# Real matmuls in place of pacing matmuls at four stage joints of a decoder step

### What does this kernel compute?

```python
def hybrid_layer(x, c, ...):
    mod = silu(c) @ w_ada + b_ada                       # shift, scale, gate
    u = rms_norm(x, norm_g) * (1 + scale) + shift
    q_a, kv_a, k_rope, z_mla, conv..., rwkv..., g_merge = split(u @ w_in)
    q = rms_norm(q_a, q_norm_g) @ w_q_b                 # part of q is roped
    o_lat = attention(q, kv_a, k_rope)                  # prompt: causal; sample: 8192 cached keys
    o_mla = (o_lat @ w_uv) * silu(z_mla)
    o_conv = short_convolution(...); o_rw = rwkv7_recurrence(...)
    merged = (sigmoid(g0) * (o_mla @ w_mla_out) + sigmoid(g1) * (o_conv @ w_conv_out)
              + sigmoid(g2) * (o_rw @ w_rwkv_out))
    return x + gate * (merged @ w_out)
```

### What was edited?

At four places pacing matmuls make way for matmuls of the stage that follows. At the end of `start`, two of the three token groups of the first chunk of `project_mla` are multiplied row by row as the rows of u are modulated. In the lift, the first four products of the merge (twelve matmuls) stand between the small steps; their gates and `o_side` are loaded in the last groups of the decode stage, and the sigmoid of these gates moves into the lift. At the recurrence's end, two of the six query-rope products of prompt attention are made. In the output tail of the first layer, two of the three groups of the next layer's first chunk are multiplied, and ScalarE's shifts of u and the root of the last group change their order. The banks of these products pass from one stage to the next.

```diff
 # end of start
-                for step in range(4):
-                    pe.wait_ge(modulated, 4 * (N_ADA // 2 - 1) + step + 1)
-                    keep_pace(pe, s, small, 1)
+                s.stream.wait(pe, 0)
+                for k in range(KD):
+                    pe.wait_ge(prompt_done, min(k + 1, KD - 1))
+                    pe.wait_ge(pair_done, k // 2 + 1)
+                    for g in range(2):
+                        t0, m = OUT_GROUPS[g]
+                        pe.matmul(next_banks[g][:, 0:m], s.stream.w(0, k), s.u[:, k, t0:t0 + m], start=(k == 0), stop=(k == KD - 1))
 # project_mla; OUT_GROUPS = ((704, 384), (192, 512), (0, 192)), begun = 2
-                pr.multiply(pe, s, QA2)
-                pr.multiply_halves(pe, s, ROPE_CHUNK)
+                first = s.stream.first["mla", l]
+                s.stream.wait(pe, first)
+                for g in range(begun, NG):
+                    t0, m = OUT_GROUPS[g]
+                    for k in range(KD):
+                        mm = pe.matmul(nbanks[g][:, 0:m], s.stream.w(first, k), s.u[:, k, t0:t0 + m], start=(k == 0), stop=(k == KD - 1))
+                    mm.then_inc(first_done, 1)
+                pr.multiply_halves(pe, s, 0)
 # recurrence's end
-                pe.wait_ge(gates.emptied, len(gates.jobs) - 1)
-                keep_pace(pe, s, gates.banks[len(gates.jobs) % 2], 2)
-                pe.wait_ge(gates.emptied, len(gates.jobs))
-                keep_pace(pe, s, gates.banks[len(gates.jobs) % 2], 9)
+                for n in range(2):
+                    pe.wait_ge(gates.emptied, len(gates.jobs) - 1 + n)
+                    rope_queries(pe, s, l, n, ring_banks[n])
 # prompt attention
-                for p in parts + pieces[:BEHIND]:
+                for p in parts[2:] + pieces[:BEHIND]:
                     prologue(0, *p)
 # decode attention, DMA queue
+                sp.wait_ge(valued, 2 * (last_page + 1))
+                sp.dma_start(first_gates, gates_of(s, 0)).then_inc(early_in, 16)
+                sp.dma_start(s.o_side[:], s.o_side_dram.rearrange("k p n -> p k n")).then_inc(early_in, 16)
+                sp.wait_ge(early_in, 32)
 # lift, TensorE (four such places) and ScalarE
-                keep_pace(pe, s, pace, 2)
+                merge_product(pe, s, l, 0, Y[0])
...
+                for br in range(3):
+                    act.activation(first_gates[:, br, :], first_gates[:, br, :], ACT.Sigmoid)
 # output tail, TensorE
-                keep_pace(pe, s, pace, 3)
+                s.stream.wait(pe, s.stream.first["mla", l + 1])
+                pe.wait_ge(shifted, KD)
+                pe.wait_ge(samples, 3)
+                next_chunk(0)
                 sums(2)
-                keep_pace(pe, s, pace, 2)
-                pe.wait_ge(rooted, 3)
-                keep_pace(pe, s, pace, 2)
-                pe.wait_ge(inverted, 6)
-                keep_pace(pe, s, pace, 2)
-                for k in (3, 6, KD):
-                    pe.wait_ge(scaled, 2 * KD + k)
-                    keep_pace(pe, s, pace, 2)
+                pe.wait_ge(shifted, 2 * KD)
+                next_chunk(1)
+                pe.wait_ge(scaled, 3 * KD)
+                keep_pace(pe, s, pace, 1)
 # output tail, ScalarE
                 square(2 * KD + 5)
+                shift(1, range(0, 3))
                 square(2 * KD + 6)
+                shift(1, range(3, 5))
                 square(2 * KD + 7)
-                shift(1, range(KD))
+                shift(1, range(5, KD - 1))
                 root(2)
+                shift(1, range(KD - 1, KD))
                 shift(2, range(KD))
```

More of the change, by code:

```diff
@@ L26 @@
 KEYS = PAGE // ROWS
+BRANCHES = [(4, 0), (2, 4), (2, 6)]
 GROUP = P // ROWS
@@ L355, in start @@
         ada = Modulation(ph, s, [(0, n + part) for n in range(N_ADA // 2) for part in (0, N_ADA // 2)], bufs, ph.sb("rows", [P, 2, Modulation.WC]))
-        small, rb = ph.bank("small"), [ph.bank(f"rb{i}") for i in range(2)]
+        small, rb = ph.bank("small"), list(next_banks)
         xb = [[ph.bank(f"x{i}") for i in range(2)], rb]
@@ L474, in modulate_prompt @@
                     act.wait_ge(modulated, 4 * (k // 2 + 1))
-                    act.activation(s.u[:, k, 0:SEQ], s.u[:, k, 0:SEQ], ACT.Identity, scale=s.gain[0][:, k, 0:1], bias=s.mod[0][:, k, 0:1])
+                    act.activation(s.u[:, k, 0:SEQ], s.u[:, k, 0:SEQ], ACT.Identity, scale=s.gain[0][:, k, 0:1], bias=s.mod[0][:, k, 0:1]).then_inc(prompt_done, 1)
                 ada.copy_act(act, 0)
@@ L889, in project_mla @@
         apart = ph.sb("apart", [P, KD, P])
-        nbanks = [ph.bank(f"n{g}") for g in range(NG)]
+        nbanks = list(first_banks) + [ph.bank("n2")]
+        begun = 2
         pair = PairProjection(ph, s, u_sums, "mla", l, (2, 4, 6, 8), [ph.bank(f"p{i}") for i in range(3)], s.o_side[:].rearrange("p k t -> p (k t)"))
@@ L901, in _ @@
                 s.stream.load_apart(sp, pair.first + 3, apart[:])
-                pr.load_behind(sp, QA2)
-                sp.wait_ge(pr.multiplied, NG * N_SINGLE)
+                sp.wait_ge(first_done, NG - begun)
+                s.stream.load(sp, s.stream.first["mla", l] + s.stream.NW)
+                sp.wait_ge(pr.multiplied, NG)
                 s.stream.load(sp, pair.first + 5)
@@ L914, in token_sums @@
                     pe.wait_ge(added, (1, 3)[i])
+                    if not i:
+                        pe.wait_ge(first_kept, NG)
                     if i:
@@ L950, in _ @@
                 act.wait_ge(eps_set, 1)
-                for g, (t0, m) in enumerate(THIRDS):
+                for g, (t0, m) in enumerate(OUT_GROUPS):
                     to = s.cq[:, 2, t0:t0 + m]
-                    pr.empty(act, QA2, g, to, ACT.Copy)
-                    act.wait_ge(pr.emptied, g + 1)
+                    if g >= begun:
+                        act.wait_ge(first_done, g - begun + 1)
+                    act.activation(to, nbanks[g][:, 0:m], ACT.Copy).then_inc(first_kept, 1)
+                    act.wait_ge(first_kept, g + 1)
                     act.activation(sq[:, 2, t0:t0 + m], to, ACT.Square).then_inc(squared, 1)
                 for g, (h0, m) in enumerate(HALF_THIRDS):
-                    act.wait_ge(pr.multiplied, NG * ROPE_CHUNK + g + 1)
+                    act.wait_ge(pr.multiplied, g + 1)
                     for half in range(2):
                         op = act.activation(kraw[64:128, half * HALF_T + h0:half * HALF_T + h0 + m],
-                                            pr.bank(ROPE_CHUNK, g)[64 * half:64 * half + 64, 0:m], ACT.Copy)
+                                            pr.bank(0, g)[64 * half:64 * half + 64, 0:m], ACT.Copy)
                     op.then_inc(pr.emptied, 1)
@@ L1813, in keep_row, with rope_queries, recurrences @@
         dve.tensor_copy(self.rows[:, 2 * q:2 * q + 2].rearrange("i b h j -> i (b h j)"), bank[0:64, :]).then_inc(kept, 1)
-def recurrences(nc, s, l, raw, raw_s, state, state_s, wa, wa_in, rows, rows_in):
+def rope_queries(pe, s, l, n, bank):
+    part, g = divmod(n, NG)
+    t0, m = THIRDS[g]
+    c = s.stream.first["attn", l]
+    s.stream.wait(pe, c)
+    for k in range(3):
+        mm = pe.matmul(bank[:, 0:m], s.stream.w(c, 3 * part + k), s.cq[:, k, t0:t0 + m], start=(k == 0), stop=(k == 2))
+    return mm
+def recurrences(nc, s, l, raw, raw_s, state, state_s, wa, wa_in, rows, rows_in, ring_banks):
     N, L, HD, NP = RB, CHUNK, R_HEAD, SEQ // RB
@@ L1887, in recurrences @@
         sample = SampleRecurrence(ph, s, raw_s, state_s, wa, rows, tiles)
-        gates = GateFiller(ph, s, l, [ph.bank(f"gate_bank{i}") for i in range(2)], [sample.E, E])
+        gates = GateFiller(ph, s, l, ring_banks, [sample.E, E])
         sample.banks(gates, T0, T1, A0, A1, half(Q, 0), half(Q, 1))
@@ L2375, in rwkv, with prompt_attention @@
         free_sums()
-        recurrences(nc, s, l, raw_p, raw_s, state_p, state_s, wa, wa_in, rows, rows_in)
-def prompt_attention(nc, s, l, q_lat, q_pe, pages):
+        R = ring_banks()
+        recurrences(nc, s, l, raw_p, raw_s, state_p, state_s, wa, wa_in, rows, rows_in, R)
+    return R
+def prompt_attention(nc, s, l, q_lat, q_pe, pages, R):
     NT, NP = SEQ // P, HEADS // 2
@@ L2431, in _ @@
                 sp.dma_start(s.o_side_dram[2:4].rearrange("k p n -> p k n"), s.o_rw).then_inc(o_side_out, 16)
-                sp.wait_ge(ring_written, slot[(0, "rope", 2 * NG - 1)] + 1)
+                sp.wait_ge(ring_written, written((0, "rope", 2 * NG - 1)))
                 stream.load(sp, first + stream.NW)
@@ L2458, in prologue @@
                     if what == "rope":
[L2459 to L2463, removed]
+                        mm = rope_queries(pe, s, l, n, bank)
                     elif what == "q":
@@ L2757, in decode_attention @@
         probs_turned, probs_copied, valued = (ph.sem(n) for n in ("probs_turned", "probs_copied", "valued"))
-        merged, summed = ph.sem("merged"), ph.sem("summed")
```

(77 more changed lines are left out.)

82 lines of the change are left out of this document (42 added, 40 removed).

### Where does the old version spend its time?

The page is one execution under the profiler, slowest core; times in us unless marked ns, Lnnn a source line. Parts: engine busy times, 40 slices in busy tenths (PEclk is TensorE's granted clock), DMA queues, the critical chain, the costliest instruction groups (busy, mean ns, idle before and its releaser), DMA issues. The chain is left out here.

```text
span 3337.4 us, 68717 instructions
## 1 busy us (share of the span) xinstructions
PE 3263.9 (98%) x29517; PEld 2344.6 (70%) x29517; DVE 1989.9 (60%) x3892; ACT 943.2 (28%) x2025; POOL 146.4 (4%) x168
## 2 busy tenths in 40 slices
PE   8999999999999999999999999999999999999999
PEld 5887875656666677766978878766666666777678
DVE  5545346566456687744865553466664567786565
ACT  4101012333256422221122010133332564222201
POOL 1000000000000122100000000000000001221000
PEclk8999999999999899999999999999999998999999
DMA  8122211111220377576121222111112204774531
GB/s 260 32 54 73 72 52 45 51 45 49 68 59 17 127 274 268 216 251 239 57 79 38 54 67 68 55 51 45 49 51 64 60 11 172 272 271 169 204 138 54
DMA packets 252275, 357.19 MB, mean 107 GB/s; under 512 B 47203, under 2 KB 221597, under 8 KB 243398
## 3 DMA queue, kind: packets, MB, share of 16 engines
q1 hardware_dynamic: 220166, 184.94, 18.5%
q0 software_dynamic: 15168, 151.07, 12.3%
q10 hardware_dynamic: 16640, 16.78, 1.5%
HBM read 302.17 MB, written 48.35 MB: 105 GB/s over the span
## 5 line engine op out<-in xcount | busy, mean ns | idle before, releaser
L1434 PE MATMUL rwkv_gate_bank<-u,stream_ring 128*128 128x364 f32 (+1 forms) x1728 | 612.3, 486 | 2.5 <-PEq L1305 2.5
L1434 PEld LDWEIGHTS rwkv_gate_bank<-u,stream_ring 128*128 128x128 f32 x1728 | 303.3, 189 | 149.8 <-issue 8.0
L2851 PE MATMUL dec_s_bank<-u,att_q_rows 32*64 32x256 f32 x8192 | 245.0, 386 | 0.0
L2851 PEld LDWEIGHTS dec_s_bank<-u,att_q_rows 32*64 32x64 f32 x8192 | 189.1, 134 | 37.4 <-issue 13.4
L2908 ACT ACTIVATE page_probs<-dec_s_bank,dec_minus_top 128x1024 f32<-128x1024 f32 x64 | 71.3, 1114 | 337.1 <-DVE dec_minus_top L2945 337.1
L2942 DVE TENSOR_REDUCE dec_group_top<-dec_s_bank 128x1 f32<-128x1024 f32 x64 | 78.3, 1224 | 125.7 <-PE dec_s_bank L2851 125.7
L2502 PE MATMUL attn_s<-u 96*128 96x512 f32 (+3 forms) x384 | 146.2, 490 | 6.2 <-issue 3.4
L3177 DVE TENSOR_TENSOR merge_prod<-merge_sig,merge_y 128x364 f32<-128x364 f32 (+1 forms) x144 | 76.2, 531 | 116.8 <-PE merge_y L3150 92.8
L3150 PE MATMUL merge_y<-o_mla,stream_ring 128*128 128x364 f32 (+1 forms) x384 | 125.5, 470 | 1.4 <-PEq L3019 1.4
L3150 PE MATMUL merge_y<-o_side,stream_ring 128*128 128x364 f32 (+1 forms) x384 | 124.9, 468 | 0.0
L2926 DVE STREAM_TRANSPOSE u<-dec_ckv 128x2048 f32<-128x2048 f32 x52 | 116.9, 2285 | 0.3 <-DMA dec_ckv<-in_cache_mla_ckv_dram,page_row 0.3
(11 more groups left out here) (734 smaller groups left out, 6510.5 us busy)
## 6 DMA issues: line engine op xcount, KB each, us to landing
stream_ring<-in_w_in_dram SPq DMA_DIRECT2D x96, 512.0 KB, 4.2
merge_sig<-gates_feature_major SPq DMA_DIRECT2D x16, 1632.0 KB, 7.5
u<-in_w_ada_dram ACTq DMA_DIRECT2D x16, 1024.0 KB, 14.3
gates_feature_major<-rwkv_gate_stage SPq DMA_DIRECT2D x72, 182.0 KB, 1.9
gates_feature_major<-rw_raw_p SPq DMA_DIRECT2D x24, 272.0 KB, 2.7
gates_feature_major<-rwkv_gate_stage SPq DMA_DIRECT2D x36, 180.0 KB, 2.0
start_ada<-in_w_ada_dram SPq DMA_DIRECT2D x6, 1024.0 KB, 13.5
x_feature_major<-o_mla SPq DMA_DIRECT2D x2, 2176.0 KB, 9.9
```

Of the source, the lines that this page charges most:

```text
L1434: mm = pe.matmul(self.banks[j % 2][:, 0:m], self.stream.w(self.first + n - self.early, k), self.s.u[:, k, t0:t0 + m], start=(k == 0), stop ...
L2851: mm = pe.matmul(S[64 * half:64 * half + NQ, 512 * i:512 * i + NK], q, keys, start=(cb == 0), stop=(cb == BLOCKS))
```

### What were the times without the change?

| what | value |
|---|---|
| median of three runs | 3340.2 us (3338.39 to 3342.57) |
| profiled execution: its own time, its span | 3339.65 us, 3337.4 us |
| TensorE busy, share of the span | 3263.9 us, 98% |
| VectorE, ScalarE busy | 60%, 28% |
| granted TensorE clock, mean; from 46 to 54 us; from 1700 to 1706 us | 0.989; 0.50; 0.52 |
| pacing matmuls: ends of the two recurrences, two lifts, output tail, start | 44, 32, 30 and 8 records |

### What happened to the run time?

Change in run time: -1.0%.

| what | before | after |
|---|---|---|
| median | 3340.07 us (3338.39 to 3342.57) | 3305.84 us (3304.57 to 3306.11) |
| ratio | | 0.9899, 95% interval 0.9887 to 0.9911 |
| profiled execution: its own time, its span | 3339.65 us, 3337.4 us | 3304.57 us, 3302.7 us |
| TensorE busy | 3263.9 us, 98% | 3234.5 us, 98% |
| granted clock, mean | 0.989 | 0.991 |

What follows compares the result with a forecast made beforehand. TensorE, busy 98% of the span, was taken to bound the kernel. Gains of 11.5 (tail), 9 (lifts), 8.5 (recurrences) and 1.5 us (start) sum to 30.5, taken as 29: 3311 us, range 3304 to 3321 us.

Steps and rivals of the forecast that it cites:

- The strongest rival inside one joint: Lift: the early loads and early sigmoid carry the gain; products put back return under 2 us, 3306 to 3308 us; no chance given.
- The output tail: End of first layer: 12.2 us of the next chunk go ahead of the joint, less a 0.5 us stall; gain 11.5 us.
- its wait for ScalarE's shifts: Output tail: the chunk's moved matmuls wait for ScalarE's shifts of u, perhaps 1 to 2 us.
- The stall behind the first chunk: After the output tail's joint: VectorE's sums and rotary key have 10 us of cover instead of 22; costs 0.5 us.
- The lifts: Lift and merge: 7.3 us of matmuls leave the merge, the lift grows about 3 us; gain 4.5 us per layer, 9 us.
- the buffer of the early loads: Decode stage's end: the last buffer the early loads need is free about 20 us ahead, so they should land in time.
- The recurrences' ends: Recurrence's end: two rope products of 1.82 us replace 4.91 us of pacing; gain 4.2 us per layer, 8.5 us.
- ScalarE's first evictions: Recurrence's end: ScalarE's first evictions come after the joint and cost 0.5 us.
- Start: End of start: chunk begins at 48.7 instead of 53.2 us at half clock, about 2 us less VectorE's stall; gain 1.5 us.
- small waits: Whole kernel: allowance for small waits not seen, lowering the summed gain from 30.5 to 29 us.
- The way to no gain: Output tail, lifts, decode ends: half clock without pacing and early loads give back 30 us or more, 3342 us; slower 0.03.

### Why was the prediction right, and where it was off?

**The main cause.** Useful matmuls now fill time in which TensorE paced or waited, and the stages that follow are shorter by them. Both traces were cut at matmuls that the change leaves alone; by these stretches the joints bring 29.6 us of the 34.7: 12.07 at the output tail, 4.77 and 4.01 at the lifts, 4.11 and 2.60 at the recurrences' ends, 2.85 at start, less 0.41 and 0.42 for VectorE after the first chunk. That it is the work moved in, and not the pacing taken out, is shown by the kernel before with the pacing merely removed: 3350.1 us, 10 us slower. The lengths of the stages say it too: from its last output product to the next stage the tail takes 14.6 us after 14.7, the lifts take 2.6 and 3.3 us more than before, and only the recurrences' ends are shorter, by 0.6 us each. The strongest rival inside one joint falls too: with the lifts' products back in the merge, but o_side and the gates still loaded early, 4.0 us came back in each layer and only 0.76 us stayed.

**The output tail** was forecast at 11.5 us, 12.2 of matmuls moved less 0.5 of stall. It gave 12.07 less 0.42, so 11.65. The tail ends as late after the last output product as it did (14.6 and 14.7 us): the chunk's 12.2 us went into pacing and waits, and its wait for ScalarE's shifts, forecast at 1 to 2 us, was 1.12. With this joint alone put back the kernel took 3318.4 us, 12.5 more, and the tail's stretch grew by 11.3. So 0.75 of the 12.07 us hang on the clock and not on the matmuls: the pacing of the kernel before ran there in part at half clock (0.52 from 1700 to 1706 us, behind a wait of 3.36 us) and ended at 1709.5, 2 us after ScalarE's last shift, so it held the stage open. What the new order of ScalarE's shifts is worth by itself was not tried.

**The stall behind the first chunk.** The prediction counted that VectorE's sums and the rotary key have 10 us of cover instead of 22, and cost 0.5 us. The timeline of VectorE in the changed kernel, layer 1, shows it: VectorE works without a pause from the joint on, and the row that the sixth pair product waits for ends at 81.77 us. The products ahead of it begin 1.83 us apart, so by that it would have begun at 81.58; it began at 81.92. The stretch grew by 0.41 us.

```profile
71.39 2.42 DVE L722 TENSOR_TENSOR u_sums<-u 128x2176 f32<-128x2176 f32 x1
73.73 0.69 DVE L804 TENSOR_TENSOR o_side<-stream_ring,mla_apart 128x512 f32<-128x512 f32 x1
...
79.49 1.28 DVE L1019 TENSOR_TENSOR kpe<-kpe,mla_swapped 32x1088 f32<-32x1088 f32 x1
80.79 0.44 DVE L816 TENSOR_TENSOR o_side<-o_side 128x272 f32<-128x272 f32 x1
81.33 0.44 DVE L821 TENSOR_TENSOR o_side<-o_side,mla_p 128x272 f32<-128x272 f32 x1
```

```profile
81.92 2.07 PE L786 MATMUL mla_p<-u_sums,o_side 128*128 128x272 f32 x8 [0.17 <-DVE o_side L821]
```

**The lifts** were forecast at 9 us and gave 8.78. The prediction gave both layers 4.5; only the first had waited for o_side (1.05 us where the second had 0.30), so it is 4.77 there and 4.01 in the second. One step of it was looser than it said: the buffer of the early loads was to be free 20 us ahead of the decode stage's end. They are issued at 1407.0 and 1407.4 us, 13 to 14 us ahead; the later one takes 12.9 us to land, which is 1420.3, and the last matmul of the decode stage ends at 1420.7. So they fit by some 0.4 us, and the lift begins as soon after that matmul as before (0.99 us). The issues of the changed kernel from 1400 to 1432 us (size, time to landing):

```profile
o_side<-o_side_feature_major SPq DMA_DIRECT2D x1, 2176.0 KB, 12.9
latents<-gates_feature_major SPq DMA_DIRECT2D x1, 1632.0 KB, 6.9
```

**The recurrences' ends** were forecast at 8.5 us and gave 6.7. The mechanism held: 4.1 us in the first layer. Its own terms, 4.91 us of pacing less 0.5 for ScalarE's first evictions, make 4.4 and not the 4.2 that it took; the wait behind the joint is 0.80 us where it was 0.30, so the evictions cost the 0.5 us that were counted. In the second layer the joint gave as much in a trace without a fall of the clock (4.08), but in the changed kernel's own trace the clock was at half for a few us early in that recurrence, which took 1.5 back. Windows of the changed kernel:

```profile
2150.00:2155.00 5.00, 4.78 (x89) 3.77 (x88) 3.81 (x8) 0.17 (x1) 0.00 (x0) 0.92 0.10 37
2155.00:2160.00 5.00, 5.00 (x72) 3.49 (x71) 2.58 (x8) 0.00 (x0) 0.00 (x0) 0.74 0.01 3
```

**Start** is the term that was mis-sized: forecast 1.5 us, measured 2.85 less 0.41, so 2.44, and with this joint alone put back its stretch grew by 2.74 us. The prediction left the first rows at half clock until about the time at which the clock had risen before. It rose sooner: 5.1 us after the last modulation matmul began, where it was 7.4, and 2.2 us less at half clock are worth the missing 1 us. That is not one lucky execution: seven kernels were traced (the one before, the changed one and five variants of them), and in the four with this part of the change it rose 3.9 to 5.4 us after that matmul, in the three without it 6.9 to 7.4. Windows of the kernel before and of the changed kernel:

```profile
46.00:52.00 6.00, 5.19 (x19) 4.23 (x16) 1.83 (x7) 2.92 (x4) 0.00 (x0) 0.50 0.96 244
52.00:58.00 6.00, 5.70 (x16) 3.18 (x15) 4.80 (x4) 0.00 (x0) 0.00 (x0) 0.74 0.99 407
```

```profile
46.00:52.00 6.00, 5.54 (x11) 3.23 (x12) 1.83 (x7) 1.65 (x3) 0.00 (x0) 0.53 0.89 289
52.00:58.00 6.00, 6.00 (x17) 3.04 (x16) 0.00 (x0) 0.00 (x0) 0.00 (x0) 1.00 1.03 424
```

**What the sum missed.** The time, 3305.8 us, lies in the lower part of the range (3304 to 3321). The joints were put at 30.5 us and gave 29.6. The forecast of 3311 us took 1.5 us off for small waits, and knew nothing of 5.1 us that lie outside the joints: 1.27 before the last modulation matmul, and 2.52 and 1.26 in the two attention stretches, in which the clock falls as decode begins. In the kernel before, the first decode windows had a clock of 0.83 over 50 us, in the changed kernel 0.86:

```profile
1120.00:1170.00 50.00, 46.59 (x687) 33.55 (x683) 31.82 (x44) 15.94 (x31) 11.29 (x11) 0.83 0.59 228
```

```profile
1112.00:1162.00 50.00, 46.47 (x699) 32.75 (x697) 32.99 (x44) 16.96 (x32) 11.29 (x11) 0.86 0.62 235
```

Nothing of the change lies in those 50 us. Against the kernel before, the attention stretch was between 2.8 us shorter and as long in the first layer of the other six traced kernels, and between 2.3 us shorter and 0.7 longer in the second; the kernel with only the pacing removed had 1.0 and 2.3 us less there, and started its last modulation matmul 0.9 us sooner. So this part is not shown to belong to the change, and by these numbers it looks like chance: that much of the closeness to the lower end of the range is luck. What decides how long the half clock lasts was not tried.

**The way to no gain** that the prediction named, a clock that falls where pacing is gone, is real and was avoided: with the pacing removed and nothing put in, the clock was 0.50 for 14 us from the first lift on and the lift and merge took 5.7 us longer; with products in the same places it stayed at 1.00 through the lift. At the output tail even the pacing had not held it (0.52 from 1700 to 1706 us); with the products it was 1.00 from 1676 to 1700 us. The Trainium skill, "TensorE: Matmul & The Clock Gate", section "HAM oscillation — how this bites in real kernels", says that a TensorE that waits for data is throttled and begins its next work at the low clock. The trace agrees, though the waits here are short and for VectorE: after waits of 0.90 and 1.23 us between tiny matmuls, with the pacing removed, 32 records of the lift took 7.09 us instead of 3.79.

### What carries over to other kernels?

A pacing matmul is a marker of free time: look for an operation of the next stage whose inputs are ready there and whose bank can be handed over, and put it in the pacing's place, not beside it. Its worth is the matmul time that leaves the other side of the joint, less what the stage ahead of the joint grows by and what the work behind it loses in cover: list what VectorE and ScalarE begin at the joint and add it up against the shortened TensorE work. To judge a change of a few tenths of a per cent, cut the two traces at matmuls that both share; the whole times here also hold 5.1 us outside the joints, and a fall of the clock inside a stretch took 1.5 to 3.7 us.

### What was not expected of the hardware?

The granted clock can fall where TensorE is almost never idle. Early in a recurrence, among runs of narrow matmuls (64 outputs by 8 columns), it fell to half in four of the seven traced kernels, each time 33 to 34 us after the recurrence began, in either layer (for 1.5 to 3.7 us of lost time), and not in the other three, with the same instructions there. In one of them TensorE was busy for 4.78 of the 5 us ahead of a window at 0.50. At the start of the decode stage it falls in all seven; there TensorE was less busy before, for 10.5 of the 12.7 us ahead of the fall in the kernel before. Why it falls in one execution and not in another was not tried. And pacing is worth its time: taking out 57 matmuls (114 records of some 0.38 us) made the kernel 10 us slower, where the stages' earlier ends alone had been estimated to give up to 9 us.
